# Stick-breaking suffix sums: the later key tiles are added on VectorE before one multiplication by the ones

## The edit

For key tile 0 the matmuls with the later tiles all have the same weights, the tile of minus ones. The change adds those tiles first, each into the columns that it has (384 columns in all), splits the sum into a high and a low part, and multiplies each part once. The three matmuls of a part become one. GpSimd copies the first 128 columns of the sum, VectorE adds the rest and makes the low part, ScalarE makes the high part. The sums lie in the first three tiles of `MIX`, and a junk output that lay there moves.

```diff
-        gla_junk = MIX[:, 0, 0:P]
+        gla_junk = scratch[:, 7744:7744 + P]
+        sb_sum = [mix_fl[:, 768 * b:768 * b + 384] for b in range(2)]
...
 def sb_suffix(h):
     pe.wait_ge(s_sblo, h + 1)
     for part in (sb_hi[h % 2], sb_lo[h % 2]):
         for i in range(TT):
-            for i2 in range(i, TT):
+            for i2 in range(i, TT if i > 0 else 1):
                 ...
+    pe.wait_ge(s_sbsumlo, h + 1)
+    for part in (sum_hi[h % 2], sum_lo[h % 2]):
+        last = mm(sb_seg(h, 0, 1), lhsT=neg_ones_r[:, :], rhs=part, start=False, stop=True,
+                  skip_group_check=True)
     last.then_inc(s_sbsuf, 1)
...
+def sb_sum_hi(h):                                    # ScalarE
+    act.wait_ge(s_sbsum, h + 1)
+    go(sum_hi[h % 2], sb_sum[h % 2], ACT.Copy).then_inc(s_sbsumhi, 1)
...
     sb_split_hi(2 * p)
     sb_split_hi(2 * p + 1)
+    sb_sum_hi(2 * p)
+    sb_sum_hi(2 * p + 1)
...
+def sb_sums(h):                                      # VectorE
+    dve.wait_ge(s_sbspm, h + 1)
+    s_, to = sb_sp[h % 2], sb_sum[h % 2]
+    ch.link(v.tensor_tensor(to[:, 128:384], s_[:, 640:896], s_[:, 896:1152], ALU.add))
+    dve.wait_ge(s_sbone, h + 1)
+    v.tensor_tensor(to[:, 256:384], to[:, 256:384], s_[:, 1152:1280], ALU.add).then_inc(s_sbsum, 1)
+
+def sb_sum_lo(h):
+    dve.wait_ge(s_sbsumhi, h + 1)
+    v.tensor_tensor(sum_lo[h % 2], sb_sum[h % 2], sum_hi[h % 2].bitcast(F32), ALU.subtract)\
+        .then_inc(s_sbsumlo, 1)
...
 def sb_split_lo(h):
     dve.wait_ge(s_sbhi, h + 1)
+    dve.wait_ge(s_sbsum, h + 1)
...
     sb_softplus(5)                                   # VectorE, the third pair; the others alike
+    sb_sums(4)
     sb_split_lo(4)
     fill(("rg", 0))
     fill(("U", 1))
+    sb_sums(5)
     sb_split_lo(5)
+    sb_sum_lo(4)
+    sb_sum_lo(5)
     fill(("U", 3))
...
 def mask_softplus(h):                                # GpSimd
     pool.wait_ge(s_sbsp, h + 1)
     mask(sb_sp[h % 2]).then_inc(s_sbspm, 1)
+    if h >= 2:
+        pool.wait_ge(s_sbsuf, h - 1)
+    pool.wait_ge(s_sbspm, h + 1)
+    ch.wait()
+    g.tensor_copy(sb_sum[h % 2][:, 0:P], sb_sp[h % 2][:, 512:512 + P]).then_inc(s_sbone, 1)
```

More of the change, by code:

```diff
@@ L232, in build @@
         state = STb[:, :].rearrange("p (c j d) -> p c j d", c=N_CHUNKS, j=2)
-        gla_junk = MIX[:, 0, 0:P]
+        gla_junk = scratch[:, 7744:7744 + P]
+        mix_fl = MIX[:, :, :].rearrange("p a b -> p (a b)")
+        sb_sum = [mix_fl[:, 768 * b:768 * b + 384] for b in range(2)]
         mem_rows = VSb[:, :].rearrange("p (i d) -> p i d", i=MT_)
@@ L331, in build @@
         neg_ones_r = nc.alloc_sbuf_tensor_at("neg_ones_r", [P, P], F32R, offset=tri_at + P * 4)
+        mix_r = nc.alloc_sbuf_tensor_at("mix_r", [P, 4096], F32R, offset=mix_at)
+        sum_lo = [mix_r[:, 768 * b:768 * b + 384] for b in range(2)]
+        sum_hi = [mix_r[:, 768 * b + 384:768 * b + 768] for b in range(2)]
         H_hi = nc.alloc_sbuf_tensor_at("H_hi", [P, KT, T], F32R, offset=h_at)
@@ L382, in build @@
         s_sblo = sem("sb_softplus_lo_ready")
+        s_sbone = sem("sb_second_tile_placed")
+        s_sbsum = sem("sb_later_tiles_summed")
+        s_sbsumhi = sem("sb_later_tiles_hi_ready")
+        s_sbsumlo = sem("sb_later_tiles_lo_ready")
         s_tri = sem("suffix_masks_placed")
@@ L844, in sb_suffix @@
                     for i in range(TT):
-                        for i2 in range(i, TT):
+                        for i2 in range(i, TT if i > 0 else 1):
                             o = SB_SEG[i2][2]
-                            last = mm(sb_seg(h, i, i2 - i), lhsT=(neg_tri_r if i2 == i else neg_ones_r)[:, :],
-                                      rhs=part[:, o:o + T - i2 * P], start=False, stop=True,
-                                      skip_group_check=True)
+                            mm(sb_seg(h, i, i2 - i), lhsT=(neg_tri_r if i2 == i else neg_ones_r)[:, :],
+                               rhs=part[:, o:o + T - i2 * P], start=False, stop=True, skip_group_check=True)
+                pe.wait_ge(s_sbsumlo, h + 1)
+                for part in (sum_hi[h % 2], sum_lo[h % 2]):
+                    last = mm(sb_seg(h, 0, 1), lhsT=neg_ones_r[:, :], rhs=part, start=False, stop=True,
+                              skip_group_check=True)
                 last.then_inc(s_sbsuf, 1)
@@ L1875, in _ @@
             sb_softplus(1)
+            sb_sums(0)
             sb_split_lo(0)
             fill(("qg", 0))
+            sb_sums(1)
             sb_split_lo(1)
+            sb_sum_lo(0)
+            sb_sum_lo(1)
             fill(("kg", 0))
@@ L1889, in _ @@
             fill(("kg", 3))
+            sb_sums(2)
             sb_split_lo(2)
+            sb_sums(3)
             sb_split_lo(3)
+            sb_sum_lo(2)
+            sb_sum_lo(3)
             fill(("vg", 0))
@@ L1915, in _ @@
             sb_softplus(7)
+            sb_sums(6)
             sb_split_lo(6)
             fill(("rg", 2))
+            sb_sums(7)
             sb_split_lo(7)
+            sb_sum_lo(6)
+            sb_sum_lo(7)
             fill(("rg", 3))
```

## The program it belongs to

```python
z = einsum('bthd,bshd->bhts', qb, kb) * scale
log_1mb = where(mask, log_sigmoid(-z), 0.0)            # mask: s < t
suffix = cumsum(log_1mb, axis=3, reverse=True) - log_1mb   # over the keys s
A = where(mask, exp(log_sigmoid(z) + suffix), 0.0)
out = einsum('bhts,bshd->bthd', A, vb)
```

## Baseline

| | |
|---|---|
| time, median of 3 runs | 1478.35 us (1476.81 to 1480.13) |
| span of the profiled execution | 1474.7 us |
| TensorE busy | 1443.2 us (98%) |
| VectorE busy | 596.0 us (40%) |
| ScalarE busy | 326.5 us (22%) |
| GpSimd busy | 90.4 us (6%) |
| TensorE on the chain that ended last | 84% of the span |
| the suffix matmuls (L847) on that chain | 1% |

### Profiler output for the unedited kernel

One profiled execution on the slowest core, in us unless ns is written; L12 is line 12 of the kernel. 1 busy time (PEld: TensorE's weight loads), 2 busy tenths in 40 slices (PEclk: granted clock), 3 DMA queues, 4 the chain that ended last, 5 costly groups with the idle time before them and its releaser, 6 DMA issues.

```text
span 1474.7 us, 21577 instructions
## 1 busy us (share of the span) xinstructions
PE 1443.2 (98%) x8429; PEld 732.1 (50%) x8429; DVE 596.0 (40%) x1031; ACT 326.5 (22%) x477; POOL 90.4 (6%) x194
## 2 busy tenths in 40 slices
PE   7999999999999999999999999999999999999997
PEld 6878778987684333333333333333333333333333
DVE  5143565535345443233432334323343332334326
ACT  5255677423240011011110101101011010011103
POOL 0011110000001010000000000000000000000000
PEclk9999999999999999999999999999999999999999
DMA  6111142424249999999999999999999999999995
GB/s 238 58 58 58 57 172 86 172 85 148 115 181 350 352 388 405 408 396 408 404 408 409 398 412 403 407 406 404 412 399 409 408 407 411 400 410 409 410 415 231
DMA packets 96266, 461.04 MB, mean 313 GB/s; under 512 B 8289, under 2 KB 8354, under 8 KB 63426
## 3 DMA queue, kind: packets, MB, share of 16 engines
q1 hardware_dynamic: 91378, 449.83, 77.0%
q0 software_dynamic: 3328, 9.44, 2.3%
q10 hardware_dynamic: 1520, 1.21, 0.3%
HBM read 454.17 MB, written 7.34 MB: 313 GB/s over the span
## 4 chain that ended last, share of the span: by engine, by line
PE 84%; DMA 12%; SPq 2%; DVE 1%; ACT 1%; issue 0%; DVEq 0%; POOLq 0%; ACTq 0%
PE psum L1141 25%; PE psum L657 18%; PE psum L1210 12%; DMA ring<-in_w_gu 11%; PE psum L1149 8%; PE psum L1111 4%; PE psum L1219 3%; PE psum L1193 2%; PE psum L889 2%; PE psum L847 2%; PE psum L706 2%; PE psum L1102 1%; SPq L581 1%; PE psum L975 1%; PE psum L996 1%; PE psum L835 1%
## 5 line engine op out<-in xcount | busy, mean ns | idle before, releaser
L1141 PE MATMUL psum<-ring,MIX 128*64 128x512 f32 x2048 | 458.9, 596 | 5.9 <-DMA ring<-in_w_gu 5.5
L1141 PEld LDWEIGHTS psum<-ring,MIX 128*64 128x64 f32 x2048 | 140.6, 137 | 292.9 <-issue 288.5
L2329 DVE TENSOR_TENSOR X<-X,psum 128x1024 f32<-128x1024 f32 x60 | 73.3, 1221 | 262.5 <-PE psum L1111 244.8
L657 PE MATMUL psum<-ring_split,H_hi 128*128 128x512 f32 (+1 forms) x448 | 132.8, 381 | 0.3 <-DVE VGb L1812 0.3
L1210 PE MATMUL psum<-ring,RGb 128*64 128x512 f32 x512 | 120.0, 601 | 0.0
L1149 PE MATMUL psum<-ring,MIX 128*32 128x512 f32 x1024 | 119.4, 597 | 0.0
L1210 PE MATMUL psum<-ring,A 128*64 128x512 f32 x512 | 117.6, 599 | 0.3 <-DVE X L2329 0.3
L1651 ACT ACTIVATE y_hi<-psum,KDb 64x512 fp32r<-64x512 f32 x62 | 42.4, 684 | 296.4 <-PE psum L1210 296.0
L2316 DVE TENSOR_SCALAR H<-psum,KDb 16x256 f32<-16x256 f32 x64 | 30.6, 477 | 161.9 <-PE psum L1210 161.2
L1721 DVE TENSOR_TENSOR ring_split<-ring,ring_split 128x2048 fp32r<-128x2048 f32 x32 | 71.9, 2286 | 47.1 <-ACT ring_split L1372 46.9
L657 PEld LDWEIGHTS psum<-ring_split,H_hi 128*128 128x128 f32 x448 | 81.9, 190 | 16.0 <-DVE VGb L1812 0.6
(11 more groups left out here) (350 smaller groups left out, 1665.7 us busy)
## 6 DMA issues: line engine op xcount, KB each, us to landing
ring<-in_w_gu SPq DMA_DIRECT2D x128, 2048.0 KB
ring<-in_w_down SPq DMA_DIRECT2D x128, 1024.0 KB, 22.1
ring<-in_w_in SPq DMA_DIRECT2D x5, 2048.0 KB, 8.9
X<-in_x SPq DMA_DIRECT2D x8, 512.0 KB, 8.6
ring<-in_w_out SPq DMA_DIRECT2D x2, 2048.0 KB, 7.9
ring<-in_w_mk SPq DMA_DIRECT2D x2, 2048.0 KB, 7.8
ring<-in_w_mv SPq DMA_DIRECT2D x2, 2048.0 KB, 7.8
ring<-in_w_mq SPq DMA_DIRECT2D x2, 2048.0 KB, 7.9
```

The lines of the kernel that those rows point to most:

```text
L657: ins = mm(dst, lhsT=lhs(a, k), rhs=rhs(b, k), start=n == 0 and j == 0, stop=n == KT - 1 and j == 2)
L1141: last = mm(psum[h:h + CS, SET[b][u], :], lhsT=xs[b][:, k, 0:CS], rhs=gu_w(c)[:, k2, a:a + 512], start=k == 0, stop=k == KT - 1)
L2329: v.tensor_tensor(X[:, i, :], X[:, i, :], psum[:, 6:8, :].rearrange("p a b -> p (a b)"), ALU.add)\
```

## On the chip

The kernel now needs 0.51% more time.

The changed kernel takes 1485.05 us (median of 4 runs, 1481.97 to 1486.19), the kernel before 1477.58 us in the same comparison. The ratio is 1.0051, with a 95% interval of 1.0036 to 1.0066: the change costs 7.5 us, 5.3 to 9.8 us by the interval. The forecast was 1480.8 us.

The account below looks back on a forecast made before the run. TensorE was taken to bound the kernel from 90 to 215 us. The pairs' terms, +0.5, -1.1, +2.1 and +1.0, summed to +2.5 us, passed on to the end: 1480.8 us, range 1477.3 to 1484.0.

Parts of the forecast that it names:

- The third pair: Heads 4 and 5: first call wants the sum at 172 us, gets it about 175; end near 179.3, not 177.21: +2.1 us.
- The first pair: Heads 0 and 1: sum at 101.5 us, needed about 100.2; the wait eats the 1.1 us gain: +0.5 us.
- the second was to win 1.1: Heads 2 and 3: there is room for the added work, so the gain stays whole: -1.1 us.
- The fourth pair: Heads 6 and 7: 1 us of ScalarE copies ahead of the root delays the first output matmul; gain of 1.1 becomes +1.0 us.
- The whole gain: Suffix matmuls on TensorE: four of twenty fewer per head, about 0.55 us each head, 4.4 us for eight heads.
- every new wait counts in full: TensorE, 90 to 215 us: the chain is almost all matmuls, so removed matmuls and new waits both count in full.
- the stages behind pass the shift on: Behind the four pairs: the later stages pass on the summed loss of +2.5 us.
- The way to the other side: Waits mostly fall in slack, about 3 of 4.4 us stay, 1475.3 us; faster by over 0.2% was given 0.05.

## Afterwards

### Why the forecast missed

The change made the kernel 7.5 us slower; the forecast said 2.5 us slower, with 1484.0 us as the upper end of its range. The main cause is one wait in the third pair of heads and the fall of TensorE's clock that followed it. VectorE makes the low part of the first head's sum only behind the state update and the second head's adds and subtraction; TensorE stands still for 3.2 us, and then works at half clock for over 6 us. From the scores of that pair to the end of its suffix sums it takes 28.84 us where it took 22.80. With the wait filled with matmuls, and the clock full, it takes 25.92, so 2.9 of the 6.0 us are the clock and 3.1 the wait, net of the matmuls saved. With the sum made ahead of the state update and nothing else altered, the kernel takes 1478.76 us instead of 1485.05, 0.17% over the kernel before instead of 0.51%.

- The third pair was to lose 2.1 us, by a sum that comes at about 175 us, and lost 6.0. This is the step that failed. The wait was found from the right rows, but it was priced as its own length: every matmul behind it was given its old pace, and the clock was put at nothing without a reason. That is 2.9 us. The rest, about 1 us, is that the wait net of the gain is 3.1 and not 2.1 us: counted from the pair's scores the sum came 0.7 us later than worked out, and from there to the pair's end it takes 4.65 us at full clock where the forecast had 4.3. A kernel without any of the change but with a wait of 4.0 us put at this place had the half clock too, ended the pair 6.0 us later and took 1483.48 us, 6.8 us over the kernel before. So the clock's part comes with the wait and not from the added work.
- The first pair was to lose 0.5 us, because the sum comes 1.3 us and more after TensorE needs it, and lost 0.8, with a wait of 1.5 us; the second was to win 1.1 and won 0.9. Both were right in sign and near in size.
- The fourth pair was to lose 1.0 us, because ScalarE's copies come ahead of the squares and the root that gate the mixed heads. It lost 1.2. With half of the squares moved into an idle stretch of ScalarE, and the first heads' sums made early, the time fell from 1479.61 us, with early sums alone, to 1476.24, and the stretch from the last pair's suffix to the output projection from 8.40 to 6.71 us: the reason was right.
- The whole gain was put at 4.4 us. With 16 matmuls a head, and no sums made or waited for, the kernel took 1474.72 us beside 1476.65: 1.9 us, 2.7 by the ratio, and 2.2 by the traces. Four matmuls fewer are worth 0.5 us a head in the two middle pairs. In the first pair TensorE runs into the second head's split, and in the last it waits 1.0 us for the low part of the mixed tile, which before was ready just when TensorE came. The forecast took it that every new wait counts in full, but not that a matmul saved can end in a wait, and the ceiling of the gain was not lowered for it. The first and fourth pair came out near their forecasts nevertheless, which is in part luck: in both the gain of 1.1 us was put too high (it was 0.4 in the first and about nothing in the fourth), and the costs set against it were too high as well.
- That the stages behind pass the shift on was right: from the first output matmul to the end it is 1267.1 us before and 1267.8 us after.
- The way to the other side, that the waits fall into slack and 3 us of gain stay, did not occur. With the matmuls as before and all of the sums' work still done, the kernel took 1480.35 us, 3.7 us more than before (3.1 by the ratio): the work costs even when nobody waits for its result, because it delays the second head's split and ScalarE's squares.

What would the change need? With the orders mended and the change kept to the pairs that have room, three versions took 1475.10, 1475.55 and 1476.03 us, ratios of 0.9990 to 0.9992 with intervals up to 1.0000 or 1.0001. They are at most 0.1% ahead, and these runs don't show it clear of noise.

Open stays what decides whether a short wait is followed by a fall of the clock. All three traces with an idle wait of 3.2 or 4.0 us had the half clock, from late in the wait or just behind it, for 6.8 us in two of them and 10.2 in the third. Waits of 0.8 to 1.8 us were followed by a fall in some executions and not in others. Near 141 us, behind 16 matmuls of two columns each and with no wait of more than 0.2 us just before it, six of the thirteen traces have a fall, which costs 1.6 us. Such a fall alone makes two profiles of one kernel differ by more than what separates the mended versions.

### What to carry to other kernels

Where TensorE is the chain, price a new wait as its length plus, where it is long, the matmuls behind it at half clock; a wait of over 3 us in the third pair, the only place where one was tried, cost 2 to 3 us on top. When work is moved from TensorE to the others, read the order of their programs up to the moment at which TensorE needs the result: one line placed behind the next head's work cost more than all the saved matmuls brought. And before a gain is counted, look for waits of length zero: consumers that arrive just as their operand does turn a gain into idle time.

### What the runs showed of the hardware

The granted clock fell to half behind an idle TensorE, and the same wait filled with matmuls to unread PSUM columns kept it full: 0.50 against 1.00 in the three us behind it, and 3.82 against 2.10 us for 14 suffix matmuls. The Trainium skill, TensorE: Matmul & The Clock Gate, section "What's actually happening", says that the throttled state is the default and that activity releases it; by that rule matmuls of no use protect those behind them, and these traces agree. The clock also fell near 141 us in the kernel before, where TensorE did not wait: behind 16 matmuls of two columns each it stood at 0.66 in the three us from 141 us.

GpSimd's masks slowed down beside VectorE's instructions with two SBUF inputs, from 1.03 to 2.22 us beside the subtraction and to 2.59 with the adds too: the adds of one head lengthened the masks of the other by 0.37 us, and ScalarE's split behind them started 0.4 us later.
